# Twelve of rwkv's 58 half pieces per layer turned by TensorE and ScalarE, not by VectorE

## Chip, core and metric

One NeuronCore of a Trainium2 chip runs the whole program, two layers of a small diffusion backbone, in float32. The metric is the device time of one execution in microseconds. The kernel before took 3650.5 us (median of 3 runs, 3636.51 to 3654.89).

## What is computed

Each layer has three token mixers (attention, rwkv, a short convolution) behind one projection, and a feed-forward part, PEER, that picks experts by product keys. Two pieces of the reference matter here.

```python
def rwkv_scan(r, w, k, v, a, b, s0, reverse):
    def step(s, inp):
        r_t, w_t, k_t, v_t, a_t, b_t = inp
        sa = jnp.einsum('bhij,bhj->bhi', s, a_t)
        s = s * w_t[:, :, None, :] + sa[..., None] * b_t[:, :, None, :] + v_t[..., None] * k_t[:, :, None, :]
        return s, jnp.einsum('bhij,bhj->bhi', s, r_t)
    s_fin, ys = lax.scan(step, s0.astype(jnp.float32), xs, reverse=reverse)

def peer_ffn(h, wq, subkeys, u_tab, v_tab):
    ...
        act = jax.nn.gelu(jnp.einsum('thkd,td->thk', u_tab[e], xt))
        return jnp.einsum('thk,thkd->td', g * act, v_tab[e])
```

The scan runs forwards and backwards over 384 tokens; the 16,384 rows of `u_tab` (1024 numbers each, per layer) are gathered by the experts that the tokens picked. The kernel gets `u_tab` transposed, and must have it as rows in memory before the experts stage of each layer.

## The kernel before

**Stages.** Per layer: project, attention, rwkv, output, scoring, experts, finish; each is a block of five engine programs written out by hand, with semaphores between them and a barrier at its end. PSUM is eight banks, handed round in the order of a list, `turns`: the n-th product set of a stage uses bank n mod 8 and waits until the set eight places ahead of it was read out.

**The turning of `u`.** A layer's `u` comes as 128 half pieces of 128 x 1024 (512 KB). POOL loads them, four buffers deep (`rows_load`, L264). VectorE turns each in 32 x 32 squares (`rows_turn`, L277, the instruction on L287); SP stores each with four DMAs of 128 KB, whose access patterns put the squares in place (`rows_move`, L301, DMA on L310), from four places. A load waits for the turn of the piece four ahead (`rows_fetch`, L291), a turn waits for its load and for the stores of the piece four ahead. How many pieces are turned at which point of VectorE's program is set by the `TURN_` constants: 30 in project, 22 in attention, 58 in rwkv, 18 in output and scoring. All other work of the stages goes on around them, and in VectorE's program the turns stand in line with it.

**rwkv** (`rwkv`, L837). Opening: the key norm (`kk2`), decays and rates, the gate and the transposes of v (`vT`). Two turns stand in VectorE's program behind the product that feeds the key norm (L1033). Then six gram sets, one turn behind each. Then, for each of two directions `d`: the inverse of a triangular matrix in `N_LEVELS` = 6 levels, three turns behind each of five; ten turns (`TURN_CHUNKS`, L1141); then

- TensorE makes GW, H, EF and QZ, six sets each (L1313 to L1348), ScalarE reads out GW and H (L1010 to L1018), VectorE reads out EF (L1147 to L1151) and QZ (L1158 to L1162), only after its ten turns;
- VectorE copies the first state (L1167), and the scan begins: five steps of two groups, TensorE's products on L1368 and L1370, VectorE's update of the state on L1180 and of y on L1184. In the first direction the gram sets of the second stand between the steps.

At the end come three sums over heads, `bonus`, `mean`, `var` (TensorE L1383), ScalarE's square root (L1022), and VectorE's reciprocal and last products (L1215 to L1225). SP loads the output weights (4 x 1 MB) once the second direction's QZ sets are done, and stores the states.

Of the kernel before, what the change touches and what calls it, by code (L numbers as in the profile page):

```python
# [36 lines left out]
TURN_KEYS, TURN_GRAMS, TURN_LEVEL, TURN_CHUNKS, TURN_OUT, TURN_Q = 2, 1, 3, 10, 4, 6  # L37
# [238 lines left out]

def rows_turn(c, dve, count):  # L277
# [3 lines left out]
    for m in range(r.by_dve, min(r.by_dve + count, r.end)):  # L281
        dve.wait_ge(c.rows_came[m % ROWS_IN], 16 * (m // ROWS_IN + 1))
        if m >= ROWS_OUT:
            dve.wait_ge(c.rows_kept[m % ROWS_OUT], 16 * QUADS * (m // ROWS_OUT))
        out = r.turned[:, m % ROWS_OUT, :].rearrange("p (e k n) -> p k e n", e=QUADS, k=KD)
        came = r.came_in[:, m % ROWS_IN, :].rearrange("p (k e n) -> p k e n", e=QUADS, k=KD)
        c.nc.vector.transpose(out, came).then_inc(c.rows_turned, 1)  # L287
    r.by_dve = min(r.by_dve + count, r.end)


def rows_fetch(c, pool, count):  # L291
# [3 lines left out]
    for m in range(r.by_pool, min(r.by_pool + count, r.end - ROWS_IN)):  # L295
        pool.wait_ge(c.rows_turned, m + 1)
# [4 lines left out]
def rows_move(c, sp, count):  # L301
# [535 lines left out]
def rwkv(c, l, pT, mixT, tables):  # L837
# [4 lines left out]
    turns += [("gate", g) for g in range(2)] + [("vT", g) for g in range(2)]  # L842
    GH = [(g, hh) for g in range(2) for hh in range(2)]
# [9 lines left out]
    for d in range(2):  # L853
# [6 lines left out]
        for n, (s_, step) in enumerate(scans):  # L860
            turns += [("scan", d, s_, step, g) for g in range(2)]
            if d == 0:
                turns += gram_turns(1, *GT[n])
        if d == 0:
            turns += gram_turns(1, *GT[len(scans)])
    turns += [(n, g) for n in ("bonus", "mean", "var") for g in range(2)]

    with ExitStack() as ctx:
        s = Stage(c, ctx, f"rwkv{l}", turns, ["zeroed", "states_in", "squashed", "sigmoids", "kk2_in", "kk_root",
                                          "vdone", "exps_asked", "exps", "chunk_ops", "levelled", "seeded",  # L870
                                          "states", "state_out", "sums_in", "centred", "var_root", "adone"])
# [43 lines left out]
        with nc.Block(no_gpsimd_drain=True) as block:  # L915

            @block.sync
            def _(sp):
# [6 lines left out]
                rows_move(c, sp, TURN_KEYS + len(GT) * TURN_GRAMS)  # L925
                for d in range(2):
# [1177 lines left out]
```

## Time and profile before

| what | value |
|---|---|
| median of the runs | 3650.5 us |
| the profiled execution's own time | 3652.74 us |
| its span, first to last instruction | 3650.9 us |
| PE busy, share of the span | 2604.0 us, 71% |
| DVE busy | 2189.7 us, 60% |
| ACT busy | 674.4 us, 18% |
| POOL busy | 1751.9 us, 48% |
| mean granted TensorE clock | 0.89 |
| mean memory traffic | 330 GB/s |

PE is TensorE, PEld its weight loads, DVE VectorE, ACT ScalarE; times are microseconds from the span's start unless marked ns. A row of a timeline gives start and length, the engine, the kernel's line, the operation, out<-in, the count of records (a float32 product has two, a transpose one), and in brackets the idle time before it with what ended it. A row of a window gives the stretch and its length, then the busy time of PE, PEld, DVE, ACT and POOL with the records, then the granted TensorE clock (1.00 is 2.4 GHz, 0.50 is 1.2), the DMA engines' busy share and GB/s.

rwkv takes from 309 to 595 in layer 0 and from 2114 to 2401 in layer 1.

### The profile page before, as it was taken

The page shows a single profiled execution, that of the slowest core. Times are in us where ns is not written, and L with a number is a line of the kernel's source. Part 1 is how long each engine was busy: PE and PEld are TensorE (multiplying, and loading weights), DVE is VectorE, ACT ScalarE, POOL GpSimd, SP SyncE. Part 2 cuts the span into 40 slices and gives each one's busy share as a digit, 9 for nine tenths or more (in the row PEclk, how much of TensorE's full clock was granted, in tenths as well). Part 3 has the DMA queues.
Part 4 walks back from the last instruction along what each step waited for, and adds up shares of the span by engine and source line. Part 5 has one row for each costly group of instructions (what it writes and reads, how often), then busy time and mean ns, then how long its engine had stood idle before and what let it go on. Part 6 is the DMA issues. An engine that isn't in the chain of part 4 may idle for free. (4 is left out here: it accounts for less than half of the span.)

```text
span 3650.9 us, 32823 instructions
## 1 busy us (share of the span) xinstructions
PE 2604.0 (71%) x10294; PEld 1469.0 (40%) x10294; DVE 2189.7 (60%) x4600; ACT 674.4 (18%) x1888; POOL 1751.9 (48%) x1834
## 2 busy tenths in 40 slices
PE   4853886836677888888759458858367777777775
PEld 2842785822222333333229337758122222222221
DVE  1568776897544444445455787778875454544445
ACT  1313121311111111111122231113111111111111
POOL 0021110027777777777731311100377777777774
PEclk7866887979999999999989668879699999999998
DMA  9896977649999999999979867964599999999996
GB/s 353 320 304 191 307 232 251 223 154 348 356 380 387 411 410 410 411 410 409 409 297 355 277 204 253 314 217 151 203 346 391 409 409 409 409 407 405 409 408 268
DMA packets 434046, 1206.40 MB, mean 330 GB/s; under 512 B 51658, under 2 KB 185290, under 8 KB 421842
## 3 DMA queue, kind: packets, MB, share of 16 engines
q0 software_dynamic: 258048, 939.64, 67.2%
q1 hardware_dynamic: 174228, 258.27, 20.3%
q10 hardware_dynamic: 1600, 6.39, 0.5%
q8 instruction: 86, 1.41, 0.2%
q14 instruction: 84, 0.69, 0.1%
HBM read 1061.47 MB, written 142.64 MB: 330 GB/s over the span
## 5 line engine op out<-in xcount | busy, mean ns | idle before, releaser
L1888 PE MATMUL acc<-exp_v_in,exp_diag 128*128 128x512 f32 x3072 | 1517.4, 624 | 574.0 <-ACT exp_diag L1857 504.6
L1757 DVE CUSTOM_DVE_ANT_0 exp_u_in<-exp_u_in,h_tok 128x1024 f32<-128x1024 f32 x768 | 940.8, 1226 | 1002.2 <-DMA exp_u_in<-u_rows,exp_eid 1001.0
L1888 PEld LDWEIGHTS acc<-exp_v_in,exp_diag 128*128 128x128 f32 x3072 | 541.0, 193 | 1538.9 <-DMA exp_v_in<-in_v,exp_eid 985.9
L1712 POOL DMA_INDIRECT exp_u_in<-u_rows,exp_eid x768 | 747.0, 973 | 475.8 <-issue 228.3
L1712 POOL DMA_INDIRECT exp_v_in<-in_v,exp_eid x768 | 831.1, 1082 | 234.3 <-issue 145.8
L267 POOL DMA_DIRECT2D rows<-in_u x256 | 135.7, 530 | 1140.1 <-DVE rows L287 1078.7
L287 DVE STREAM_TRANSPOSE rows<-rows 128x1024 f32<-128x1024 f32 x256 | 310.3, 1232 | 205.2 <-DMA u_rows<-rows 182.9
L1866 ACT ACTIVATE exp_gel<-exp_dot 128x2 f32<-128x2 f32 x384 | 78.1, 203 | 1730.3 <-DVE exp_dot L1757 1730.2
L1857 ACT ACTIVATE exp_diag<-ident,exp_w 128x128 f32<-128x128 f32 x768 | 260.0, 386 | 0.4 <-PE acc L1888 0.2
L562 PE MATMUL project_bank<-project_hs,project_ws 128*128 128x384 f32 x960 | 176.8, 346 | 30.8 <-DVE project_hs L550 21.3
L562 PEld LDWEIGHTS project_bank<-project_hs,project_ws 128*128 128x128 f32 x960 | 174.2, 196 | 33.4 <-DVE project_hs L550 22.0
L562 PE MATMUL score_bank<-score_xs,score_ws 128*128 128x384 f32 x768 | 144.4, 344 | 14.0 <-DVE score_ws L525 7.7
L562 PEld LDWEIGHTS score_bank<-score_xs,score_ws 128*128 128x128 f32 x768 | 135.3, 192 | 16.3 <-DVE score_ws L525 9.7
L1480 PE MATMUL output_bank<-output_ws,output_hs 128*128 128x256 f32 x576 | 76.8, 299 | 36.0 <-DVE output_hs L550 36.0
L1480 PEld LDWEIGHTS output_bank<-output_ws,output_hs 128*128 128x128 f32 x576 | 75.8, 208 | 37.1 <-issue 37.1
L1291 PE MATMUL rwkv_bank<-rwkv_Dm,rwkv_Ak 128*128 128x128 f32 x480 | 72.8, 308 | 21.8 <-DVE rwkv_Ak L1109 21.6
L163 PE MATMUL exp_bank<-ring,cond_silu 128*2 128x256 f32 x384 | 86.8, 379 | 0.0
L1291 PEld LDWEIGHTS rwkv_bank<-rwkv_Dm,rwkv_Ak 128*128 128x128 f32 x480 | 65.7, 216 | 28.3 <-DVE rwkv_Ak L1109 27.9
L1010 ACT COPY rwkv_Ym<-rwkv_bank 128x384 f32<-128x384 f32 x80 | 38.3, 479 | 187.0 <-PE rwkv_bank L1291 187.0
L1303 PE MATMUL rwkv_bank<-rwkv_DT,rwkv_Ym 128*128 128x128 f32 x480 | 64.7, 275 | 0.0
L1757 DVE DVE_READ_ACCUMULATOR2_ANT exp_dot<- 128x1 f32 x768 | 63.6, 83 | 0.0
L1748 DVE TENSOR_TENSOR exp_w<-exp_gel,exp_share 128x2 f32<-128x2 f32 x384 | 60.2, 157 | 0.4 <-ACT exp_gel L1866 0.4
(295 smaller groups left out, 2499.8 us busy)
## 6 DMA issues: line engine op xcount, KB each, us to landing
rows<-in_u POOLq DMA_DIRECT2D x256, 512.0 KB, 6.8
u_rows<-rows SPq DMA_DIRECT2D x1024, 128.0 KB, 5.9
ring<-in_w_ada SPq DMA_DIRECT2D x48, 1024.0 KB, 7.9
ring<-in_w_in SPq DMA_DIRECT2D x20, 1024.0 KB, 9.1
ring<-in_wq SPq DMA_DIRECT2D x16, 1024.0 KB, 7.0
exp_u_in<-u_rows,exp_eid POOLq DMA_INDIRECT x768, 7.9
exp_v_in<-in_v,exp_eid POOLq DMA_INDIRECT x768, 7.9
ring<-in_w_out SPq DMA_DIRECT2D x8, 1024.0 KB, 10.0
```

The costliest lines, as they stand in the source:

```text
L163: ins = c.nc.tensor.matmul(out, c.silu[:, k, :], w[:, k, :], start=False, stop=(k == KD - 1))
L267: eng.dma_start(c.rows.came_in[:, m % ROWS_IN, :], c.dram["u"][m // NK, j // 2, :, (j % 2) * D:(j % 2 + 1) * D]).then_inc(c.rows_came[m % ...
L287: c.nc.vector.transpose(out, came).then_inc(c.rows_turned, 1)
L562: ins = c.nc.tensor.matmul(s.bank[b][:, 0:TOK], w[:, a, n % 2, k, :], hs[:, v, k, :], start=(k == 0 and i == 0), stop=(k == KD - 1 and i = ...
L1291: ins = mm(bank[b][:, tile_cols(t)], Ak[:, g, hh, t, :], Dm[:, g, hh, t, :], start=True, stop=True)
L1303: ins = mm(bank[b][:, tile_cols(t)], *((Dt, Yt) if name == "invX" else (Yt, Dt)), start=True, stop=True)
L1480: ins = nc.tensor.matmul(bank[b][:, 0:NW], hs[:, v, k, t * P:(t + 1) * P], w[:, a, k, :], start=(k == 0 and i == 0), stop=(k == KD - 1 and ...
L1712: nc.gpsimd.indirect_dma_start(into, None, rows, bass.IndirectOffsetOnAxis(eid[:, t, k:k + 1], 0)).then_inc(landed, 16)
L1757: V.tensor_tensor_reduce(u_of(n), u_of(n), h_tok[:, t, :], 1.0, 0.0, ALU.mult, ALU.add, dot[:, j % 8, n % G:n % G + 1]).then_inc(S["dots"], 1)
L1857: nc.scalar.activation(diag[:, n % DIAGS, :], c.ident[:, :], ACT.Identity, scale=w[:, j % 8, n % G:n % G + 1]).then_inc(S["diag_done"], 1)
L1866: nc.scalar.activation(gel[:, j % 8, :], dot[:, j % 8, :], ACT.Gelu_apprx_tanh).then_inc(S["gelu_done"], 1)
L1888: ins = nc.tensor.matmul(acc[2 * t + h][:, :], diag[:, n % DIAGS, :], v_of(n)[:, 512 * h:512 * h + 512], start=(k == 0), stop=(k == ST - 1))
```

## The change

Twelve of the 58 pieces of a layer in rwkv are turned by TensorE, in eight transposes of 128 x 128 into two banks (`rows_transpose`), and read out by ScalarE with two copies (`rows_evict`): the first four of the stage, and its last eight. A piece so turned lies as whole rows and is stored with one DMA, not four. The ten turns behind each inverse become five. The two turns behind the key norm go; VectorE's `rows_turn` there only steps over the first four pieces. Of the last eight, four are turned between the steps of the second direction's scan, two between the products `mean` and `var`, two behind `var`; ScalarE reads these out behind the copies of H, the last two behind its square root. POOL's and SP's waits for such a piece go by ScalarE's read-out (`rows_done`), and SP stores the last eight at its program's end. The number of pieces per stage stays: 4 + 46 + 8.

```diff
-TURN_KEYS, TURN_GRAMS, TURN_LEVEL, TURN_CHUNKS, TURN_OUT, TURN_Q = 2, 1, 3, 10, 4, 6
+TURN_GRAMS, TURN_LEVEL, TURN_CHUNKS, TURN_OUT, TURN_Q = 1, 3, 5, 4, 6
+
+PE_FIRST, PE_SCANS, PE_LAST = 4, 4, 4
+BEFORE_RWKV = 10 * TURN_PROJECT + TURN_OPENING + TILES * (TURN_SCORES + 4 * TURN_VALUES)
+BEFORE_SCANS = BEFORE_RWKV + PE_FIRST + 2 * TILES * TURN_GRAMS + 2 * ((N_LEVELS - 1) * TURN_LEVEL + TURN_CHUNKS)
+BY_PE = tuple(range(BEFORE_RWKV, BEFORE_RWKV + PE_FIRST)) + tuple(range(BEFORE_SCANS, BEFORE_SCANS + PE_SCANS + PE_LAST))
...
+def rows_done(c, m):
+    if by_pe(m):
+        b, r = c.rows.stage.steps.at("rowsT", m % NK, 1)
+        return c.rows.stage.free[b], r + 1
+    return c.rows_turned, sum(not by_pe(n) for n in range(m + 1))
...
+def rows_transpose(c, s, pe, m):
+    pe.wait_ge(c.rows_came[m % ROWS_IN], 16 * (m // ROWS_IN + 1))
+    for h in range(2):
+        b, r = s.steps.at("rowsT", m % NK, h)
+        pe.wait_ge(s.free[b], r)
+        for k in range(4 * h, 4 * h + 4):
+            ins = c.nc.tensor.transpose(s.bank[b][:, (k % 4) * P:(k % 4 + 1) * P],
+                                        c.rows.came_in[:, m % ROWS_IN, k * P:(k + 1) * P], c.ident[:, :])
+        ins.then_inc(s.full[b], 1)
...
+def rows_evict(c, s, act, m):
+    rows_place_free(c, act, m)
+    for h in range(2):
+        b, r = s.steps.at("rowsT", m % NK, h)
+        act.wait_ge(s.full[b], r + 1)
+        out = c.rows.turned[:, m % ROWS_OUT, :].rearrange("p (q k n) -> p k q n", q=QUADS, k=KD)[:, 4 * h:4 * h + 4]
+        c.nc.scalar.copy(out, s.bank[b][:, :].rearrange("p (k q n) -> p k q n", k=4, q=QUADS)).then_inc(s.free[b], 1)
...
 def rows_fetch(c, pool, count):
...
-        pool.wait_ge(c.rows_turned, m + 1)
+        pool.wait_ge(*rows_done(c, m))
         rows_load(c, pool, m + ROWS_IN)
...
 def rows_move(c, sp, count):
...
+        if by_pe(m):
+            sp.dma_start(c.u_rows[m // 2, :, m % 2, :], place).then_inc(kept, 16)
+            continue
...
+                    if d == 1:
+                        rows_move(c, sp, PE_SCANS + PE_LAST)
                     sp.wait_ge(S["states"], 64 * (d + 1))
...
                 exps(0)
+                for m in range(PE_FIRST):
+                    rows_evict(c, s, act, l * NK + BEFORE_RWKV + m)
...
+                for m in range(in_scans, at_last + PE_LAST // 2):
+                    rows_evict(c, s, act, m)
                 for g in range(2):
                     b, r = at("var", g)
                     act.wait_ge(free[b], r + 1)
                 nc.scalar.activation(t_exc, t_exc, ACT.Sqrt).then_inc(S["var_root"], 1)
+                for m in range(at_last + PE_LAST // 2, at_last + PE_LAST):
+                    rows_evict(c, s, act, m)
...
-                rows_turn(c, dve, TURN_KEYS)
+                rows_turn(c, dve, PE_FIRST)
...
                     ins.then_inc(full[b], 1)
+                for m in range(PE_FIRST):
+                    rows_transpose(c, s, pe, l * NK + BEFORE_RWKV + m)
                 for g in range(2):
                     pe.wait_ge(free[at("vT", g)[0]], at("vT", g)[1] + 1)
...
                         if d == 0:
                             grams(1, *GT[n])
+                        elif n < PE_SCANS:
+                            rows_transpose(c, s, pe, in_scans + n)
...
                     if name == "var":
+                        for m in range(at_last, at_last + PE_LAST // 2):
+                            rows_transpose(c, s, pe, m)
                         pe.wait_ge(S["centred"], 1)
...
+                for m in range(at_last + PE_LAST // 2, at_last + PE_LAST):
+                    rows_transpose(c, s, pe, m)
```

`rows_place_free` is the wait for the stores of the piece four ahead, counted in one or four DMAs. Pieces are numbered 0 to 127 in a layer: 52 to 55 and 102 to 109 are TensorE's.

Behind the last level of an inverse VectorE's program, which read (rwkv_ET is the first of the EF results):

```order
L287 STREAM_TRANSPOSE rows<-rows 128x8x4x32 x3
L1136 TENSOR_TENSOR rwkv_DT<-rwkv_DT,rwkv_bank 128x384 x4
L287 STREAM_TRANSPOSE rows<-rows 128x8x4x32 x10
L1147 TENSOR_TENSOR rwkv_ET<-rwkv_bank,rwkv_headones 128x256
L1149 TENSOR_TENSOR rwkv_ET<-rwkv_ET,ident 128x256
```

now reads:

```order
L316 STREAM_TRANSPOSE rows<-rows 128x8x4x32 x3
L1207 TENSOR_TENSOR rwkv_DT<-rwkv_DT,rwkv_bank 128x384 x4
L316 STREAM_TRANSPOSE rows<-rows 128x8x4x32 x5
L1218 TENSOR_TENSOR rwkv_ET<-rwkv_bank,rwkv_headones 128x256
L1220 TENSOR_TENSOR rwkv_ET<-rwkv_ET,ident 128x256
```

The turns in one line went from ten to five; nothing else moved there. TensorE's program from the second direction's fourth scan step to the stage's end (the new `rows` rows are the transposes; headones is the matrix of the sums over heads) now reads:

```order
L1442 MATMUL rwkv_bank<-rwkv_Ak,rwkv_Dm 128x64
L1444 MATMUL rwkv_bank<-rwkv_Dm,rwkv_ET 128x128
L1442 MATMUL rwkv_bank<-rwkv_Ak,rwkv_Dm 128x64
L1444 MATMUL rwkv_bank<-rwkv_Dm,rwkv_ET 128x128
L328 MATMUL rwkv_bank<-ident,rows 128x128 x8
L1442 MATMUL rwkv_bank<-rwkv_Ak,rwkv_Dm 128x64 x2
L1461 MATMUL rwkv_bank<-pT,rwkv_headones 128x384 x2
L1461 MATMUL rwkv_bank<-rwkv_y,rwkv_headones 128x384 x2
L328 MATMUL rwkv_bank<-ident,rows 128x128 x16
L1461 MATMUL rwkv_bank<-pT,rwkv_headones 128x384 x2
L328 MATMUL rwkv_bank<-ident,rows 128x128 x16
```

Before, the rows without `rows` stood alone, in the same order. SP's program at the same place, from the last turned pieces on, now reads:

```order
L366 DMA u_rows<-rows 32x4x256 x80
L153 DMA ring<-in_w_out 128x2048 x4
L1000 DMA out_new_state_T<-rwkv_Dm 64x64 x4
L361 DMA u_rows<-rows 128x1024 x8
L978 UNCONDITIONAL_BRANCH
```

Here 100 stores stood ahead of the output weights, and none behind them; now eight stores, of a whole piece each, stand behind the weights and the states.

## Rows read from the trace of the kernel before

**Rows 1.** Page, part 5, VectorE's turns: count | busy, mean ns | idle before.
```profile
L287 DVE STREAM_TRANSPOSE rows<-rows 128x1024 f32<-128x1024 f32 x256 | 310.3, 1232 | 205.2 <-DMA u_rows<-rows 182.9
```

**Rows 2.** Timeline of VectorE, layer 0, first direction: start, us, instruction, idle before.
```profile
445.87 0.39 DVE L1147 TENSOR_TENSOR rwkv_ET<-rwkv_bank,rwkv_headones 128x256 f32<-128x256 f32 x1
...
456.06 0.36 DVE L1167 COPY rwkv_Dm<-rwkv_Ym 128x128 f32<-128x128 f32 x2
```

**Rows 3.** Timeline of TensorE in the same stretch.
```profile
433.67 0.60 PE L1333 MATMUL rwkv_bank<-rwkv_BK_tok,ring 128*128 128x256 f32 x2
...
440.39 0.44 PE L1344 MATMUL rwkv_bank<-ring 128*64 128x128 f32 x4
...
441.10 0.44 PE L1344 MATMUL rwkv_bank<-ring 128*64 128x128 f32 x4
```

**Rows 4.** Timelines of VectorE and TensorE, the other three ends.
```profile
552.32 0.44 PE L1344 MATMUL rwkv_bank<-ring 128*64 128x128 f32 x4
...
564.61 0.36 DVE L1167 COPY rwkv_Dm<-rwkv_Ym 128x128 f32<-128x128 f32 x2
...
2248.48 0.44 PE L1344 MATMUL rwkv_bank<-ring 128*64 128x128 f32 x4
...
2260.43 0.36 DVE L1167 COPY rwkv_Dm<-rwkv_Ym 128x128 f32<-128x128 f32 x2
...
2344.49 1.25 DVE L287 STREAM_TRANSPOSE rows<-rows 128x1024 f32<-128x1024 f32 x1 [1.31 <-DMA u_rows<-rows]
...
2355.05 0.44 PE L1344 MATMUL rwkv_bank<-ring 128*64 128x128 f32 x4
...
2369.15 0.37 DVE L1167 COPY rwkv_Dm<-rwkv_Ym 128x128 f32<-128x128 f32 x2
```

**Rows 5.** Windows in the scans, by engine, then clock, DMA share, GB/s.
```profile
456.53:461.00 4.47, 4.47 (x19) 3.49 (x20) 0.96 (x4) 0.89 (x3) 0.00 (x0) 0.52 0.02 5
461.00:463.49 2.49, 2.49 (x22) 1.96 (x20) 2.07 (x6) 0.89 (x3) 0.00 (x0) 1.00 0.00 0
565.07:572.88 7.81, 7.33 (x36) 6.71 (x36) 4.17 (x18) 0.00 (x0) 0.00 (x0) 0.68 0.99 415
2369.62:2378.39 8.77, 8.35 (x36) 7.95 (x36) 4.19 (x18) 0.00 (x0) 0.00 (x0) 0.50 0.94 385
```

**Rows 6.** Transposes elsewhere (windows, timeline of TensorE) and a copy (ScalarE's groups).
```profile
98.00:99.00 1.00, 1.00 (x7) 1.00 (x6) 1.00 (x4) 0.86 (x3) 0.00 (x0) 0.52 1.04 389
99.00:100.00 1.00, 0.81 (x8) 0.57 (x6) 0.93 (x4) 1.00 (x4) 0.00 (x0) 1.00 0.82 332
...
95.11 4.70 PE L578 MATMUL begin_bank<-ident,begin_x 128*128 128x128 f32 x24
...
291.58 1.53 PE L795 MATMUL att_bank<-ident,att_prob 128*128 128x128 f32 x12 [3.19 <-DVE att_prob L749]
...
L1575 ACT COPY h_tok<-score_bank 128x512 f32<-128x512 f32 x12 | 6.0, 598 | 0.0
```

**Rows 7.** Timelines, closing sums of layer 0: TensorE, ScalarE, VectorE.
```profile
581.39 1.56 PE L1383 MATMUL rwkv_bank<-pT,rwkv_headones 128*128 128x384 f32 x4 [1.71 <-DVE pT L1208]
...
583.62 1.28 ACT L1022 ACT_TABLE_LOAD   x1 [40.67 <-DVE pT L1212]
...
593.67 0.96 DVE L1225 TENSOR_TENSOR mixT<-rwkv_y,rwkv_gate 128x768 f32<-128x768 f32 x1
```

**Rows 8.** Page, part 6, transfers: count, KB, us to landing; one window.
```profile
rows<-in_u POOLq DMA_DIRECT2D x256, 512.0 KB, 6.8
u_rows<-rows SPq DMA_DIRECT2D x1024, 128.0 KB, 5.9
...
ring<-in_w_out SPq DMA_DIRECT2D x8, 1024.0 KB, 10.0
...
582.00:595.00 13.00, 0.95 (x3) 0.20 (x2) 9.81 (x8) 2.12 (x2) 0.00 (x0) 0.70 0.00 0
```

**Rows 9.** Timeline of TensorE, opening of layer 0.
```profile
336.73 0.88 PE L1262 MATMUL rwkv_bank<-ident,hT 128*128 128x128 f32 x3 [10.41 <-DVE hT L1077]
```

More of the change, by code:

```diff
@@ L274, in rows_begin, with by_pe, stores_of, rows_place_free @@
         rows_load(c, eng, m)
+def by_pe(m):
+    return m % NK in BY_PE
+def stores_of(m):
+    return 1 if by_pe(m) else QUADS
+def rows_done(c, m):
[3 more added lines that the diff above has]
+    return c.rows_turned, sum(not by_pe(n) for n in range(m + 1))
+def rows_place_free(c, eng, m):
+    if m >= ROWS_OUT:
+        eng.wait_ge(c.rows_kept[m % ROWS_OUT], 16 * sum(stores_of(n) for n in range(m % ROWS_OUT, m, ROWS_OUT)))
 def rows_turn(c, dve, count):
@@ L281, in rows_turn @@
     for m in range(r.by_dve, min(r.by_dve + count, r.end)):
+        if by_pe(m):
+            continue
         dve.wait_ge(c.rows_came[m % ROWS_IN], 16 * (m // ROWS_IN + 1))
[L283 to L284 removed]
+        rows_place_free(c, dve, m)
         out = r.turned[:, m % ROWS_OUT, :].rearrange("p (e k n) -> p k e n", e=QUADS, k=KD)
@@ L305, in rows_move @@
     for m in range(r.by_sp, min(r.by_sp + count, r.end)):
-        sp.wait_ge(c.rows_turned, m + 1)
-        turned = r.turned[:, m % ROWS_OUT, :].rearrange("p (e n) -> p e n", e=QUADS)
-        kept = c.u_rows[m // 2, :, m % 2, :].rearrange("(e i) (q n) -> q i e n", e=QUADS, q=QUADS)
+        sp.wait_ge(*rows_done(c, m))
+        place, kept = r.turned[:, m % ROWS_OUT, :], c.rows_kept[m % ROWS_OUT]
+        if by_pe(m):
+            sp.dma_start(c.u_rows[m // 2, :, m % 2, :], place).then_inc(kept, 16)
+            continue
+        turned = place.rearrange("p (e n) -> p e n", e=QUADS)
+        rows = c.u_rows[m // 2, :, m % 2, :].rearrange("(e i) (q n) -> q i e n", e=QUADS, q=QUADS)
         for q in range(QUADS):
-            sp.dma_start(kept[q], turned[q * SQUARE:(q + 1) * SQUARE]).then_inc(c.rows_kept[m % ROWS_OUT], 16)
+            sp.dma_start(rows[q], turned[q * SQUARE:(q + 1) * SQUARE]).then_inc(kept, 16)
     r.by_sp = min(r.by_sp + count, r.end)
@@ L316, in rows_end @@
     for i in range(ROWS_OUT):
-        sp.wait_ge(c.rows_kept[i], 16 * QUADS * len(range(i, c.rows.end, ROWS_OUT)))
+        sp.wait_ge(c.rows_kept[i], 16 * sum(stores_of(n) for n in range(i, c.rows.end, ROWS_OUT)))
 def begin(c):
@@ L842, in rwkv @@
     turns += [("gate", g) for g in range(2)] + [("vT", g) for g in range(2)]
+    piece_turns = lambda first, count: [("rowsT", m, h) for m in range(first, first + count) for h in range(2)]
+    turns += piece_turns(BEFORE_RWKV, PE_FIRST)
+    in_scans, at_last = l * NK + BEFORE_SCANS, l * NK + BEFORE_SCANS + PE_SCANS
     GH = [(g, hh) for g in range(2) for hh in range(2)]
@@ L863, in rwkv @@
                 turns += gram_turns(1, *GT[n])
+            elif n < PE_SCANS:
+                turns += piece_turns(BEFORE_SCANS + n, 1)
         if d == 0:
             turns += gram_turns(1, *GT[len(scans)])
-    turns += [(n, g) for n in ("bonus", "mean", "var") for g in range(2)]
+    turns += [(n, g) for n in ("bonus", "mean") for g in range(2)] + piece_turns(BEFORE_SCANS + PE_SCANS, PE_LAST // 2)
+    turns += [("var", g) for g in range(2)] + piece_turns(BEFORE_SCANS + PE_SCANS + PE_LAST // 2, PE_LAST // 2)
     with ExitStack() as ctx:
@@ L871, in rwkv @@
                                           "states", "state_out", "sums_in", "centred", "var_root", "adone"])
+        c.rows.stage = s
         at, bank, full, free, S = s.steps.at, s.bank, s.full, s.free, s.named
@@ L924, in _ @@
                                      dram["state_T"][l, d, h]).then_inc(S["states_in"], 16)
-                rows_move(c, sp, TURN_KEYS + len(GT) * TURN_GRAMS)
+                rows_move(c, sp, PE_FIRST + len(GT) * TURN_GRAMS)
                 for d in range(2):
@@ L944, in _ @@
                 nc.gpsimd.memset(BK_tok[:, :, :, :, :, :], 0.0).then_inc(S["zeroed"], 1)
-                rows_fetch(c, pool, TURN_KEYS + len(GT) * TURN_GRAMS + 2 * ((N_LEVELS - 1) * TURN_LEVEL + TURN_CHUNKS))
+                rows_fetch(c, pool, at_last + PE_LAST - c.rows.by_pool)
             @block.scalar
@@ L1225, in _ @@
                 nc.vector.tensor_tensor(mixT[:, 4:6, :], y[:, :, :], gate[:, :, :], ALU.mult)
+                rows_turn(c, dve, PE_SCANS + PE_LAST)
             @block.tensor
@@ L1373, in _ @@
                             grams(1, *GT[n])
+                        elif n < PE_SCANS:
+                            rows_transpose(c, s, pe, in_scans + n)
                     if d == 0:
```

## The prediction

> **What bounds the kernel now.** I read the page's groups first. VectorE's 256 turns are its second largest group, 1.23 us each, and of the 205.2 us in which VectorE stood idle before them 182.9 ended with a store of a turned piece [rows 1]: a turn waits for its place, and the place for the memory. Whether that costs time is settled by the stage, so I then took the timelines of VectorE and TensorE behind an inverse. In layer 0, first direction, VectorE comes out of its ten turns at 445.87 and only then takes the first of the six EF results; the copy of the first state, with which the scan can begin, starts at 456.06 [rows 2]. TensorE had begun the second EF set at 433.67, so the first was ready then, 12 us before VectorE looked at it, and its first two QZ sets ran at 440.39 and 441.10, after which all eight banks were taken [rows 3]. So in this stretch the chain runs through the turns, not through TensorE; the other three ends look alike [rows 4]. Third, the scans: here TensorE and VectorE hand over to each other and neither has slack [rows 5]. Last, transposes and copies elsewhere in the kernel [rows 6], the closing sums [rows 7], and the transfers [rows 8].
>
> **The change, term by term.** The sum is made against the profiled execution, 3652.7 us, which is 2.2 us above the median of the runs (3650.5).
>
> *Five turns fewer behind each inverse* (the gain). With five turns VectorE must be free before the first EF set is there. The closest case is layer 1, second direction: the fifth turn begins at 2344.49 and is over 1.25 later, at 2345.7 [rows 4], and the first EF set is there one run of five sets (440.39 - 433.67 = 6.7 us [rows 3]) ahead of the QZ start of 2355.05 [rows 4], at 2348.3. So from there TensorE sets the pace: EF as now, then six QZ sets of 0.71 us (441.10 - 440.39), no longer held up by full banks, and at most one more 0.71 for VectorE's last pair: QZ start + 5.0. That moves the first-state copy from 456.06 to 445.4, from 564.61 to 557.3, from 2260.43 to 2253.5 and from 2369.15 to 2360.0 [rows 2 to 4]: 10.7 + 7.3 + 6.9 + 9.1 = **34.0 us** gained. Twenty turns and their waits leave VectorE here, but only these 34 us lie on the chain; TensorE's own EF and QZ are late next.
>
> *Scans of the first direction.* Nothing is edited here, but TensorE now waits some 1 us for VectorE ahead of them, today for all but the first pair of VectorE's EF and QZ work. Today the first step takes 4.47 us and the next, with the same work, 2.49: the granted clock is 0.52 in the first (1.2 GHz, but for its end) and 1.00 in the second (2.4) [rows 5]. Between 0 and 2.0 per layer; I take half, **2 us** gained in both layers.
>
> *Scans of the second direction, four pieces.* Behind each of the first four steps stand eight transposes. Twelve in a row at the high clock take 1.53 us, so eight take 1.0; at 24 in 4.70, nearly all at the low clock, eight take 1.6 [rows 6]. TensorE issues in order, so the next step's products queue behind them. Against that, VectorE's two updates of the step run meanwhile, and at the high clock the scan itself is shorter. The scans take 7.8 and 8.8 us today [rows 5]. Bounds per layer: 0, if the clock pays for it, and 6.4, if four times 1.6 comes on top. I take 2, nearer the low end, because TensorE comes into these scans from dense products: **4 us** lost.
>
> *Closing sums, four pieces.* Two pieces, 16 transposes, 2.0 us, go into the 1.71 us that TensorE idles before the variance product [rows 7]: 0.3 late, or 1.4 at the low clock. ScalarE's four copies of them (0.60 each, the row of the same shape [rows 6]) stand ahead of its square root, and each copy waits for its piece's place: bounds 0 and 4 per layer, taken 1: **2 us** lost. The last two pieces lie behind the root, under VectorE's reciprocal and closing products: from the root's table load at 583.62 to the last product's end at 594.6 are 11 us [rows 7]; without that cover they would cost 2.4.
>
> *Opening, four pieces.* 32 transposes are 6.3 us at the low clock, in a stretch where TensorE idles 10.4 [rows 9]. VectorE loses two turns ahead of the key norm, which may gain up to 2.5 per layer if it stood on the path; ScalarE's eight copies, 4.8, push back its token copies, which could cost 1. I take **0**. POOL asks for the next pieces now when ScalarE has copied one, not when VectorE has turned one; a load lands in 6.8 [rows 8], and VectorE's next turn stands behind gram products that TensorE starts at 336.73 at the earliest [rows 9], so this too has cover.
>
> *Transfers.* Nothing is added in bytes; a piece turned by TensorE is stored with one DMA in place of four, so SP's issue shrinks. But eight pieces per layer move past the loads of the output weights: 8 loads and 8 stores, 8.4 MB, some 20 us at the rate of those weights (4.2 MB in 10.0 [rows 8]). SP has all eight stores behind those weights and behind the state's stores. From the earlier QZ end to the stage's end there are some 33 us (in layer 0 some 557 to 590), of which the weights take 10: it just fits, the last of it into time in which no transfer runs today [rows 8]. Taken **0**; up to 4 per layer lost, where the first loads of the output stage queue behind the last pieces.
>
> Sum: -34.0 - 2 + 4 + 2 = -30.0, so 3652.7 - 30 = **3622 us**, 0.8% under the median shown. A measurement of this kernel can tell some 0.5% (18 us) from no change.
>
> **Rule against trace.** The 24 transposes with which the program's first stage ends (95.11 to 99.8) begin at the low clock, 0.52 still in the slice from 98, and in that from 99, with nothing but transposes on TensorE since 95.11, the clock is granted in full, 1.00 [rows 6]. So here transposes do raise the clock, and the scans filled with them should stay at 2.4 GHz. The Trainium skill, "TensorE: Matmul & The Clock Gate", section "PE-mode transpose", says the opposite: that transposes don't count as busy work and the full clock doesn't engage for them. By that rule the first rival below would be the likeliest; the trace speaks against it, at one place.
>
> **Rivals.**
> 1. *The transposes keep the scans cold.* TensorE stays at 1.2 GHz through the scans and sums of the second direction: 6.4 in place of 2 per layer, 1.4 more at the sums, and nothing gained at the first direction's scans: -34 + 12.8 + 2.8 + 2 = -16, 3636 us. For it: layer 1's scans run today at 0.50 throughout, though TensorE's records fill 8.35 of 8.77 us [rows 5]. Against it: the slice above. Chance 0.14. (This is what the rule of the skill's page would do here.)
> 2. *The transfers give part of it back.* The eight moved pieces don't fit before the stage's end; the output stage, where VectorE already waits for its own loads, starts them later: 6 to 8 per layer, -30 + 14 = -16, 3636 us. For it: 30 of 33 us. Against it: for 13 us at the end of the stage no transfer runs today [rows 8]. Chance 0.13.
> 3. *Slower: TensorE and ScalarE stand in line for the last pieces.* The place is the variance product and the square root. Piece 106 (the fifth of the eight) can be loaded only when 102 has been copied, and copied only when 102's store has landed, which sits in SP's queue behind 10 us of weights. If its load and store then go one after the other for 106 and 107, the root comes twice 6.8 + 5.9 [rows 8] = 25 us late in each layer: 3652.7 - 30 + 50 = 3673. It decides from 15 us per layer on. Against it: the scans and sums, which last 19 us today up to the root, run in the same time as those loads and stores. Chance 0.04.
> 4. *The turns still end too late.* If places come free 3 us later than today, VectorE, not TensorE, sets the start of EF; with 2.6 us of slack at the closest end this costs 1 to 2 us, within the forecast's range. That the edit doesn't do what it says can be left out: the order of instructions shows five turns, not ten, at all four ends.
>
> **How the numbers follow.** The forecast (3610 to 3632, as the taken values move to their near bounds) has 0.69. All gains together and no loss give -34 - 4 - 5 = -43, 3610, and some 6 us less if the runs come out at the low end of today's: 3604. Rivals 1 and 2 together with the upper bounds reach 3640. So 3604 to 3640 leaves out rival 3 and the joint of 1 and 2. Faster by over 0.5% means under 3632: nearly all of the forecast and a third of rivals 1 and 2, 0.77; within 0.5% the rest of these, 0.19; slower 0.04.
>
> **What would show it.** Behind each inverse five turns, then VectorE idle until TensorE's first EF set, and the QZ sets following without a gap: if VectorE's idle time there ends with a store, the first term is wrong. The first-state copy should come 7 to 11 us sooner after the inverse. In the second direction's scans the step should take about 1.9 to 2.1 us with the clock at 1.00; 3.4 with 0.50 means rival 1. The root's table load should follow the first-state copy by 18 to 24 us (19.0 today, 564.61 to 583.62); 34 or more is rival 3. VectorE's wait for loads in the output stage, if longer than today's, is rival 2. Wrong as a whole would be a stretch behind the inverse that is shorter, and a stage that isn't.

## The result and the profile after

The changed kernel took 3608.0 us (median of 8 runs, 3596.2 to 3617.6) where the kernel before took 3636.3 (8 runs, 3628.3 to 3654.9): ratio 0.9907, 95% interval 0.9888 to 0.9925, so 25 to 41 us faster. The profiled execution took 3596.2 us, its span is 3594.4; that is 56.6 under the profiled execution of before, more than any comparison of runs gives. The starts of VectorE's instructions tell where that lies, and so does a second profile of each kernel, taken with the experiments below (us; "turns" runs from the first of VectorE's last four updates in an inverse to the copy of the first state, "scan, levels" from there to the last update of the second inverse, "scan" to the end of the second direction's scans, "sums" on to the reciprocal; both layers added):

| part | before | before, 2nd | after | after, 2nd | forecast |
|---|---|---|---|---|---|
| opening, first inverse | 212.1 | 212.5 | 213.2 | 213.5 | 0 |
| turns, four ends | 158.3 | 161.8 | 119.8 | 123.3 | -34 |
| scan, levels (first direction) | 139.3 | 140.4 | 134.2 | 133.6 | -2 |
| scan (second direction) | 17.7 | 16.0 | 19.9 | 17.0 | +4 |
| sums | 26.0 | 23.3 | 26.3 | 32.1 | +2 |
| reciprocal to the end | 15.8 | 15.8 | 15.8 | 15.8 | 0 |
| rwkv, both layers | 569.2 | 569.9 | 529.1 | 535.3 | -30 |
| experts, layer 0 | 1070.6 | 1054.9 | 1054.9 | 1056.7 | 0 |

rwkv is 40.1 us shorter by the first pair of profiles, 34.6 by the second. The other 16 us of the first pair are the experts of layer 0, which nothing touched: the same kernel took 1070.6 us there in one execution and 1054.9 in another.

VectorE's timeline behind the four inverses after the change, the last turn and the first EF result of each:

```profile
431.11 1.25 DVE L316 STREAM_TRANSPOSE rows<-rows 128x1024 f32<-128x1024 f32 x1 [1.39 <-DMA u_rows<-rows]
435.84 0.42 DVE L1218 TENSOR_TENSOR rwkv_ET<-rwkv_bank,rwkv_headones 128x256 f32<-128x256 f32 x1 [3.48 <-PE rwkv_bank L1411]
...
529.45 1.25 DVE L316 STREAM_TRANSPOSE rows<-rows 128x1024 f32<-128x1024 f32 x1 [0.83 <-DMA u_rows<-rows]
534.07 0.42 DVE L1218 TENSOR_TENSOR rwkv_ET<-rwkv_bank,rwkv_headones 128x256 f32<-128x256 f32 x1 [3.37 <-PE rwkv_bank L1411]
...
2210.48 0.42 DVE L1218 TENSOR_TENSOR rwkv_ET<-rwkv_bank,rwkv_headones 128x256 f32<-128x256 f32 x1 [6.84 <-PE rwkv_bank L1411]
...
2302.82 2.64 DVE L316 STREAM_TRANSPOSE rows<-rows 128x1024 f32<-128x1024 f32 x2 [1.10 <-DMA u_rows<-rows]
2305.38 0.39 DVE L1218 TENSOR_TENSOR rwkv_ET<-rwkv_bank,rwkv_headones 128x256 f32<-128x256 f32 x1
```

At three ends VectorE's idle time now ends with TensorE, where before it came straight out of a turn [rows 2]: the chain has changed sides. At the fourth the turns still end last, and no idle time stands before the EF result. In the second profile after, all four waits end with TensorE (6.64, 3.56, 4.93 and 3.73 us).

The windows that answer to [rows 5], from the kernel after: the eight us ahead of the first scan, its first 4 us, both scans of the second direction, and the way from their end to the squares:

```profile
440.08:448.08 8.00, 7.56 (x99) 7.10 (x98) 7.40 (x27) 0.00 (x0) 0.00 (x0) 1.00 0.01 2
448.08:452.08 4.00, 3.54 (x28) 3.04 (x29) 2.21 (x9) 0.89 (x3) 0.00 (x0) 1.00 0.00 0
545.63:553.75 8.12, 7.70 (x68) 7.59 (x68) 4.09 (x19) 4.29 (x8) 1.59 (x3) 1.00 0.96 368
553.75:558.50 4.75, 3.20 (x11) 1.80 (x12) 3.38 (x7) 0.00 (x0) 0.53 (x1) 1.00 0.99 375
...
2315.98:2327.00 11.02, 10.61 (x68) 10.50 (x68) 4.19 (x18) 4.39 (x8) 1.58 (x3) 0.72 1.00 401
```

The same stretches in the kernel before: the eight us ahead of the first scan, its first 4 us, and the way to the squares in layer 0:

```profile
448.06:456.06 8.00, 3.96 (x44) 3.27 (x40) 7.86 (x30) 0.00 (x0) 0.00 (x0) 0.71 0.57 195
456.53:460.53 4.00, 4.00 (x17) 3.49 (x19) 0.96 (x4) 0.89 (x3) 0.00 (x0) 0.50 0.02 6
572.99:580.38 7.39, 5.49 (x8) 2.52 (x8) 3.38 (x7) 0.00 (x0) 0.00 (x0) 0.54 0.06 19
```

TensorE works 7.56 of the last 8 us before the first scan, at 1.00 (2.4 GHz); before, 3.96 of 8.00 at a mean of 0.71, and 0.50 (1.2 GHz) in the scan's first 4 us. The fourth end shows the other case: there TensorE stood idle 3.92 us before the scan, which began at the low clock, and in TensorE's timeline the transposes between the steps become faster on the way:

```profile
2316.03 0.66 PE L1442 MATMUL rwkv_bank<-rwkv_Ak,rwkv_s_init 128*128 128x64 f32 x2 [3.92 <-DVE rwkv_Dm L1238]
...
2317.87 1.91 PE L328 MATMUL rwkv_bank<-ident,rows 128*128 128x128 f32 x8
...
2321.29 1.43 PE L328 MATMUL rwkv_bank<-ident,rows 128*128 128x128 f32 x8
...
2323.44 1.04 PE L328 MATMUL rwkv_bank<-ident,rows 128*128 128x128 f32 x8
```

The closing sums of layer 0, TensorE, then ScalarE, then VectorE:

```profile
558.14 1.09 PE L328 MATMUL rwkv_bank<-ident,rows 128*128 128x128 f32 x8 [0.34 <-DMA rows<-in_u]
561.21 1.97 PE L328 MATMUL rwkv_bank<-ident,rows 128*128 128x128 f32 x8 [1.98 <-DMA rows<-in_u]
562.97 2.07 PE L1461 MATMUL rwkv_bank<-pT,rwkv_headones 128*128 128x384 f32 x4
...
565.25 1.07 ACT L340 COPY rows<-rwkv_bank 128x512 f32<-128x512 f32 x2 [11.54 <-DMA u_rows<-rows]
566.50 1.07 ACT L340 COPY rows<-rwkv_bank 128x512 f32<-128x512 f32 x2 [0.18 <-DMA u_rows<-rows]
567.59 1.28 ACT L1091 ACT_TABLE_LOAD   x1
...
564.44 1.20 DVE L1283 TENSOR_SCALAR pT<-rwkv_bank 128x384 f32<-128x384 f32 x2 [4.98 <-PE rwkv_bank L1461]
569.76 4.95 DVE L1286 RECIPROCAL pT<-pT 128x768 f32<-128x768 f32 x1 [4.12 <-ACT pT L1091]
```

TensorE stands 1.98 us before piece 107, which is still being loaded, and the variance product queues behind it; then ScalarE has to wait for the stores of 102 and 103 before it may read out 106 and 107, and only then comes the root. VectorE waits 4.98 and 4.12 us, where the kernel before had 1.00 and 2.25:

```profile
582.34 1.20 DVE L1212 TENSOR_SCALAR pT<-rwkv_bank 128x384 f32<-128x384 f32 x2 [1.00 <-PE rwkv_bank L1383]
585.79 4.95 DVE L1215 RECIPROCAL pT<-pT 128x768 f32<-128x768 f32 x1 [2.25 <-ACT pT L1022]
```

In the page after, the turns and the stores now read:

```profile
L316 DVE STREAM_TRANSPOSE rows<-rows 128x1024 f32<-128x1024 f32 x232 | 280.7, 1230 | 168.9 <-DMA u_rows<-rows 147.8
...
u_rows<-rows SPq DMA_DIRECT2D x928, 128.0 KB, 6.0
...
u_rows<-rows SPq DMA_DIRECT2D x24, 512.0 KB, 8.0
```

### The profile page after: what moved, and what is told of

It is laid out like the page before. It is cut to its first block and busy times, and to the rows that moved or that the text cites. A ratio compares the mean times of both kernels' runs of the same rounds, so it can differ in the third digit from the quotient of the medians.

```text
span 3594.4 us, 33183 instructions
## 1 busy us (share of the span) xinstructions
PE 2595.3 (72%) x10486; PEld 1468.0 (41%) x10486; DVE 2162.2 (60%) x4576; ACT 698.6 (19%) x1936; POOL 1734.6 (48%) x1834
## 3 DMA queue, kind: packets, MB, share of 16 engines
q10 hardware_dynamic: 1600, 6.39, 0.5%
## 5 line engine op out<-in xcount | busy, mean ns | idle before, releaser
L1792 POOL DMA_INDIRECT exp_u_in<-u_rows,exp_eid x768 | 757.1, 986 | 475.4 <-issue 228.6
L1792 POOL DMA_INDIRECT exp_v_in<-in_v,exp_eid x768 | 803.7, 1047 | 234.2 <-issue 155.2
L316 DVE STREAM_TRANSPOSE rows<-rows 128x1024 f32<-128x1024 f32 x232 | 280.7, 1230 | 168.9 <-DMA u_rows<-rows 147.8
L618 PEld LDWEIGHTS project_bank<-project_hs,project_ws 128*128 128x128 f32 x960 | 172.0, 194 | 35.4 <-DVE project_hs L606 23.3
L1560 PEld LDWEIGHTS output_bank<-output_ws,output_hs 128*128 128x128 f32 x576 | 74.9, 206 | 32.1 <-issue 32.1
```

The lines of the kernel that those rows point to most:

```text
L618: ins = c.nc.tensor.matmul(s.bank[b][:, 0:TOK], w[:, a, n % 2, k, :], hs[:, v, k, :], start=(k == 0 and i == 0), stop=(k == KD - 1 and i = ...
L1560: ins = nc.tensor.matmul(bank[b][:, 0:NW], hs[:, v, k, t * P:(t + 1) * P], w[:, a, k, :], start=(k == 0 and i == 0), stop=(k == KD - 1 and ...
L1792: nc.gpsimd.indirect_dma_start(into, None, rows, bass.IndirectOffsetOnAxis(eid[:, t, k:k + 1], 0)).then_inc(landed, 16)
```

## Experiments

**The opening alone.** Nine turns behind each inverse.

```diff
-TURN_GRAMS, TURN_LEVEL, TURN_CHUNKS, TURN_OUT, TURN_Q = 1, 3, 5, 4, 6
+TURN_GRAMS, TURN_LEVEL, TURN_CHUNKS, TURN_OUT, TURN_Q = 1, 3, 9, 4, 6
-PE_FIRST, PE_SCANS, PE_LAST = 4, 4, 4
+PE_FIRST, PE_SCANS, PE_LAST = 4, 0, 0
```

> Only the opening is left of the change: four pieces by TensorE there, nine turns (not ten) behind each inverse, none in the scans or sums. If the gain comes from the turns behind the inverses, each turn taken away there is worth some 2.5 us as long as VectorE is later than TensorE's first EF set: 4 x 2.5 = 10 us off, near 3626 against 3636 for the kernel before, rwkv some 5 us shorter per layer, and the scans of the second direction and the sums as long as before (8.4 to 9.4 us and 7.4 us to the squares). If the gain comes from TensorE's higher clock between scans and sums, nothing is gained here. The experts stage of layer 0 took 1070.6 us in the profile before and 1054.9 in the one after: if that belongs to pieces stored as whole rows, it is between the two here; if it varies by itself, it has no relation to the edit.

Measured: 3633.7 against 3637.2 us, ratio 0.9987 (0.9970 to 1.0005); rwkv 562.1 us in both layers together, 7 to 8 under before, the four ends together 152.1 (before 158.3 and 161.8). That is short of the 10 us expected, and by time no change is shown. Opening and first inverse took 105.8 and 105.2: the four pieces there cost nothing. Scans 9.3 and 9.3 us, at 0.50:

```profile
565.54:574.47 8.93, 8.35 (x36) 7.98 (x36) 4.20 (x18) 0.00 (x0) 0.00 (x0) 0.50 0.91 373
```

So a turn less is worth 1.5 to 2.4 us an end here, and nothing of the clock comes with it. Experts of layer 0: 1062.3.

**Without the closing pieces.** Seven turns.

```diff
-TURN_GRAMS, TURN_LEVEL, TURN_CHUNKS, TURN_OUT, TURN_Q = 1, 3, 5, 4, 6
+TURN_GRAMS, TURN_LEVEL, TURN_CHUNKS, TURN_OUT, TURN_Q = 1, 3, 7, 4, 6
-PE_FIRST, PE_SCANS, PE_LAST = 4, 4, 4
+PE_FIRST, PE_SCANS, PE_LAST = 4, 4, 0
```

> The four pieces of the closing sums go back to VectorE: seven turns behind each inverse, four pieces in the scans, none in the sums. Two more turns take 5.4 us at each end, of which VectorE's idle time today (3.5, 3.4, 6.8 and 0 us) hides a part: 2 + 2 + 0 + 5.4 = 9 us lost. The sums of layer 0 are freed of their wait for loads (4.0 us at the variance product, 1.9 at the square root): 5 to 6 us gained. Together 3 to 4 us slower than the changed kernel, near 3612. If the turns no longer set the pace at all, it is 5 us faster than the changed kernel.

Measured: 3601.3 us, ratio 0.9902 (0.9871 to 0.9933), as the changed kernel within the interval; the 3612 expected was missed, the other side of the expectation fits better. The four ends took 126.5 us, 3 to 7 over five turns and 26 under nine: at the first end, with seven turns, the last one is over just as TensorE's first EF set is ready.

```profile
434.56 1.25 DVE L316 STREAM_TRANSPOSE rows<-rows 128x1024 f32<-128x1024 f32 x1 [2.71 <-DMA u_rows<-rows]
436.00 0.42 DVE L1218 TENSOR_TENSOR rwkv_ET<-rwkv_bank,rwkv_headones 128x256 f32<-128x256 f32 x1 [0.19 <-PE rwkv_bank L1411]
```

The idle time is 0.19 us, where five turns left 3.48. The variance came 1.96 us after the squares in both layers, and the root's wait was gone: the closing pieces cost the changed kernel 5.6 to 6.3 us wherever it waits for their loads, in layer 0 of its first profile and in both layers of its second.

**Without the pieces in the scans.** Eight behind them, two of these ahead of the variance.

```diff
-PE_FIRST, PE_SCANS, PE_LAST = 4, 4, 4
+PE_MID = 2
+PE_FIRST, PE_SCANS, PE_LAST = 4, 0, 8
...
-                for m in range(in_scans, at_last + PE_LAST // 2):
+                for m in range(in_scans, at_last + PE_MID):
```

(and `PE_MID` in place of `PE_LAST // 2` wherever that stood)

> Five turns as in the change, but the four pieces of the second direction's scans are moved behind the sums: two between mean and variance, six behind the square root. If the transposes raise the clock of the scans and sums, the scans take 8.4 (layer 0) and 9.4 us (layer 1) as before, not 8.5 and 11.4, at a clock of 0.5 to 0.7, and the way from the scan's end to the squares 7.4 us again, not 4.75: 0.5 to 2.5 us lost per layer. Two pieces before the variance are in their buffers long before, so layer 0's 4 us of waiting for loads go: together within 5 us of the changed kernel, 3604 to 3612. If the clock has nothing to do with the transposes, the sums take 4.75 us to the squares here too.

Measured: 3604.1 us, ratio 0.9907 (0.9882 to 0.9931). The second side of the expectation held, and more: the scans take 6.03 us and the way to the squares 4.75, both at 1.00, with no transpose ahead of TensorE's last product in them (the first piece is turned from 555.46 on, behind the product `mean`):

```profile
545.95:551.58 5.63, 4.94 (x36) 4.32 (x36) 3.98 (x18) 0.00 (x0) 0.00 (x0) 1.00 0.95 358
551.58:556.33 4.75, 3.55 (x16) 2.45 (x17) 3.38 (x7) 0.17 (x1) 0.00 (x0) 1.00 1.00 419
```

So the scans and sums need no transposes among them to be fast. TensorE stood idle for only 0.90 us ahead of these scans, 3.7 to 4.4 in the kernel before; that this is the cause, the run on the clock further down shows. Four transposed pieces cost a fast scan 8.5 - 6.0 = 2.5 us. rwkv fell to 516.0 us, 53 under before; but from its end to the first experts instruction there were 216.7 and 215.9 us where the kernel before has 207.4 and 206.8. TensorE takes up the last two pieces only when VectorE's last product of the stage is done (569.62 to 570.58), and VectorE waits 10.36 us in the output stage, 2.69 in the changed kernel (the two windows are the last transposes and the time right behind them):

```profile
565.64 3.85 PE L329 MATMUL rwkv_bank<-ident,rows 128*128 128x128 f32 x16 [5.00 <-DMA rows<-in_u]
570.96 3.83 PE L329 MATMUL rwkv_bank<-ident,rows 128*128 128x128 f32 x16 [1.47 <-DMA rows<-in_u]
...
570.96:574.79 3.83, 3.83 (x16) 3.13 (x16) 0.00 (x0) 1.76 (x3) 0.53 (x1) 0.50 1.03 372
575.20:578.60 3.40, 0.00 (x0) 0.00 (x0) 0.00 (x0) 0.22 (x1) 0.21 (x1) 1.00 1.03 384
...
580.94 2.29 DVE L582 TENSOR_TENSOR output_ws<-ring,output_ws 128x2048 fp32r<-128x2048 f32 x1 [10.36 <-ACT output_ws L575]
```

This is the overflow of the prediction's second rival, made to happen: 18 us go back. What the output stage waits for is not a load, though: ScalarE copies the last piece until 575.4 and begins the stage's first work at 579.00.

**All four closing pieces behind the root.**

```diff
-PE_FIRST, PE_SCANS, PE_LAST = 4, 4, 4
+PE_MID = 0
+PE_FIRST, PE_SCANS, PE_LAST = 4, 4, 4
```

> All of the last four pieces behind the square root, none between mean and variance. If in layer 0 the variance product waits for the load of the pieces before it and the root for their places, as the rows say, layer 0's stage is 5 to 6 us shorter and layer 1's the same: near 3602. If the last pieces then end after the stage's last product, the output stage gets that back: the same as the changed kernel, or up to 5 us slower.

Measured: 3603.1 us, ratio 0.9909 (0.9881 to 0.9937). Variance 1.97 us after the squares, root without a wait, rwkv 527.1 us; but 209.9 and 209.3 from there to the experts, some 2.5 us a layer given back. The late pieces cost about as much behind the root as in front of it once the stage is so short.

**Seven turns, no pieces in the scans, four in the sums.**

```diff
-TURN_GRAMS, TURN_LEVEL, TURN_CHUNKS, TURN_OUT, TURN_Q = 1, 3, 5, 4, 6
-PE_FIRST, PE_SCANS, PE_LAST = 4, 4, 4
+TURN_GRAMS, TURN_LEVEL, TURN_CHUNKS, TURN_OUT, TURN_Q = 1, 3, 7, 4, 6
+PE_FIRST, PE_SCANS, PE_LAST = 4, 0, 4
```

> A version from the readings so far: seven turns behind each inverse, four pieces at the opening, none in the scans, four in the sums (two between mean and variance, two behind the root). If seven turns end just when TensorE's first EF set is there, the stretch behind the inverse is as in the run without the closing pieces (31 to 33 us); if the eight transposes behind a scan step only lengthen it, the second direction's scans take 6.0 us, not 8.5; and since the pieces of the sums wait in their buffers, the variance product comes 1.96 us after the squares. rwkv near 262 us per layer, output and scoring as before: 46 us under the kernel before, near 3590, 5 us under the changed kernel. If the pieces spill into the output stage as in the run with eight pieces in the sums, up to 9 us per layer of that are given back: near 3605.

Measured: 3594.2 us, ratio 0.9881 (0.9859 to 0.9903). Scans 6.02 us, variance at 1.96 and 2.01, output as before (207.2 and 207.4). The four ends took 129.6 us, 3 more than in the run without the closing pieces. And in both layers the clock fell right behind the scans, and the way to the squares took 7.39 us, not 4.75; rwkv came to 530.7.

```profile
546.36:551.98 5.62, 4.94 (x36) 4.32 (x36) 3.98 (x19) 0.00 (x0) 0.00 (x0) 1.00 0.92 382
551.98:559.37 7.39, 6.20 (x15) 3.66 (x16) 3.38 (x7) 0.00 (x0) 0.00 (x0) 0.54 0.66 271
```

**The changed kernel and the kernel before, once more** (no edit).

> The changed kernel once more, beside the others on one chip. If the profile's 1054.9 us for the experts of layer 0 (1070.6 before) is chance, the ratio stays near 0.990 to 0.991 and the experts of layer 0 come out anywhere from 1054 to 1071; if it belongs to the change, they are 1055 to 1060 again. rwkv 264 to 267 us in each layer; the wait of layer 0 at the variance product (4 us) is there again if it belongs to the order of the loads and not to this one execution.

> The kernel before once more, for a second profile. If the experts of layer 0 vary by themselves, they take something other than 1070.6 us here, between 1054 and 1071; if they are slower in this kernel by its own doing, 1068 to 1073 again. rwkv 284 to 285 us in both layers.

Measured: the changed kernel 3603.5 us, ratio 0.9929 (0.9902 to 0.9957); the kernel before 3638.9 in its one execution. Their parts are in the table above: the wait at the sums came again (5.86 and 6.18 us to the variance), so it stands in three of the changed kernel's four sums; where it is missing (1.96, layer 1 of the first profile), the scan ahead of it had taken 3 us longer. The kernel before took 1054.9 us in the experts of layer 0 here, so its 1070.6 was chance. rwkv took 268.2 and 267.1 us after, a little over the 264 to 267 expected, and 282.8 and 287.1 before.

**The clock by itself.** The kernel before with transposes that nothing needs.

```diff
-                    pe.wait_ge(S["seeded"], 2 * (d + 1))
+                    sb, sr = at("scan", d, *scans[0], 0)
+                    pe.wait_ge(free[sb], sr)
                     for g, t in GT:
                         b, r = at("QZ", d, g, t)
                         pe.wait_ge(free[b], r + 1)
+                        for k in range(4):
+                            tr(bank[sb][:, 0:P], c.ident[:, :], c.ident[:, :])
+                    pe.wait_ge(S["seeded"], 2 * (d + 1))
```

> The kernel before, ten turns and all, with 24 idle transposes of the identity added on TensorE ahead of each scan, four behind each of VectorE's QZ results, into the bank that the scan takes first: extra work that nothing needs. If the clock alone explains what the changed kernel gained in scans and sums, and transposes keep it up, the first scan step takes 2.5 and not 4.5 us, the second direction's scans 6.0 and not 8.4 to 9.3, the sums to the squares 4.75 and not 7.4: 7 us per layer, near 3622 against 3636. If transposes do not raise the clock, the scans stay at 0.50 and begin up to 1 us later: 3636 to 3640.

Measured: 3631.6 us, ratio 0.9987 (0.9963 to 1.0010): by time nothing is shown. The trace shows more. Ahead of three of the four scans the 24 transposes, alone on TensorE, ran mostly at the low clock and ended at the high one (0.60 to 0.65 in the mean), and all four scans ran at 1.00 from their first product on. The first step of the first direction took 2.39 and 2.38 us (TensorE's first products at 461.18 and 463.57 in layer 0), where before it took 4.47; the second direction's scans took 5.4 us in both layers from the first product to VectorE's last update, where before they took 7.81 and 8.77 [rows 5].

```profile
457.15 4.20 PE L1358 MATMUL rwkv_bank<-ident 128*128 128x128 f32 x24 [2.17 <-DVE rwkv_y L1160]
...
457.15:461.18 4.03, 4.03 (x24) 4.03 (x25) 2.10 (x12) 0.00 (x0) 0.00 (x0) 0.65 0.02 4
461.18:465.18 4.00, 4.00 (x34) 3.30 (x34) 2.38 (x8) 0.98 (x4) 0.00 (x0) 1.00 0.01 2
...
565.67:569.99 4.32, 4.32 (x25) 4.32 (x25) 2.11 (x12) 0.00 (x0) 0.00 (x0) 0.60 0.99 382
569.99:575.49 5.50, 4.87 (x38) 4.21 (x36) 3.98 (x19) 0.00 (x0) 0.00 (x0) 1.00 1.00 421
575.49:582.87 7.38, 5.49 (x8) 2.52 (x8) 3.37 (x6) 0.00 (x0) 0.00 (x0) 0.54 0.08 26
...
2362.70:2368.19 5.49, 4.87 (x38) 4.21 (x36) 3.98 (x18) 0.00 (x0) 0.00 (x0) 1.00 1.01 424
```

What the clock gave, the transposes took: at the low clock they last 4.2 to 4.5 us, and layer 0's second scan began 2.57 us behind the copy of the first state, layer 1's 0.90, where before it was 0.46. From the copy on these scans took 8.06 and 6.39 us; the way to the squares was cold again in layer 0 (7.38 at 0.54) and took 5.12 in layer 1. rwkv came to 566.8 us, 2 to 3 under before. So TensorE's work ahead of a scan, be it of no use at all, is what makes the scan fast; as a gain it counts only if that work costs nothing itself.

**Two pieces right behind the last scan step, and seven turns once more.** The edit is shown against the run with seven turns, the times are against the kernel before.

```diff
-PE_FIRST, PE_SCANS, PE_LAST = 4, 0, 4
+PE_FIRST, PE_SCANS, PE_LAST = 4, 2, 2
...
-                        elif n < PE_SCANS:
-                            rows_transpose(c, s, pe, in_scans + n)
+                        elif n == len(scans) - 1:
+                            for m in range(in_scans, at_last):
+                                rows_transpose(c, s, pe, m)
```

(`PE_LAST` in place of `PE_LAST // 2`: the other two all ahead of the variance)

> Seven turns behind each inverse and the same number of pieces as in the run with seven turns, but two pieces are transposed right behind the last scan step, ahead of the first sum, and the other two between mean and variance; none behind the root. In the run with seven turns the clock was 0.54 between the scan's end and the squares, which took 7.39 us; wherever transposes stood in the scans it was 1.00 and 4.75. If transposes ahead of the sums keep the clock up, the scans take 6.0 and the way to the squares 4.75 to 5.3 here: 2 us less per layer, rwkv 262 to 264. If the clock falls by chance of the moment, 7.4 again, and the two pieces come 0.5 us on top.

> The kernel with seven turns and four pieces in the sums once more. If it is faster than the changed kernel, its ratio is again under 0.990 (0.988 the first time, against 0.9907 and 0.993 for the changed kernel); if that was chance, 0.990 to 0.993. Scans 6.0 us; the way to the squares 7.4 if that belongs to the kernel, 4.75 in one layer or both if it is chance.

Measured: 3598.4 us, ratio 0.9877 (0.9857 to 0.9898), and 3605.2, 0.9907 (0.9880 to 0.9933). With two pieces behind the scan rwkv took 525.2 us, 4 to 10 under the changed kernel; in layer 1 scan and sums were at 1.00 (6.02 and 4.76 us). In layer 0 they took 8.18 and 6.76 us, but there the clock fell some 1.3 us into the scan, 6 us before the two pieces behind it:

```profile
546.22:547.92 1.70, 1.25 (x11) 1.28 (x12) 0.78 (x6) 0.00 (x0) 0.00 (x0) 1.00 0.81 251
547.95:554.40 6.45, 6.29 (x30) 6.07 (x29) 3.65 (x18) 0.00 (x0) 0.00 (x0) 0.50 1.01 423
...
553.83 3.62 PE L328 MATMUL rwkv_bank<-ident,rows 128*128 128x128 f32 x16
```

The plain version had rwkv at 531.7, with 6.17 and 7.39 to the squares, so there the clock fell in all four sums of its two profiles. Whether transposes right behind a fast scan keep it rests on one layer: not shown. By rwkv's length the version with two pieces behind the scan is the shortest one that gives nothing back to the output stage; by time its interval overlaps that of the changed kernel (0.9888 to 0.9925), so that it is faster was not shown.

## Why the prediction was right, and where not

The direction held, and so did the first reason. The change was forecast at -30 us (0.8%) and is -34 (25 to 41) by the ratio, and 3608 lies inside 3604 to 3640. But 3622 is only 14 under the 3636 that the kernel before takes, less than half of what the ratio gives. The step that failed is the one that puts the sum against "the profiled execution, 3652.7 us": that execution had spent 15.7 us by chance in the experts of layer 0 (a second one took 3638.9 in all), and the median of three runs shown with it, 3650.5, was itself 13 to 14 over the medians of 8 runs (those three among them) and of 20 others (3636.3, 3637.2). The sum of differences was 4 us too small by the ratio, 5 to 10 by the profiles; the level that it was taken from was some 16 too high. That 3608 lies inside the range is in part luck: the range was laid from that level too.

Term by term, by the two pairs of profiles:

- *Five turns fewer*: -34 forecast, -38.5 found by either pair. The mechanism is as told: VectorE now waits for TensorE. Some 1.4 us of the difference are QZ's pace: the first-state copy comes 4.6 us behind the first QZ product, where 5.0 was taken. The rest is scatter of TensorE's own way there, which begins QZ 23.6 to 26.9 us behind the inverse in both kernels, once after 17.1 (the fourth end of the first profile after). That five was needed was not shown: the four ends took 119.8 to 127.6 us in the four profiles with five turns and 125.0 to 131.5 in the four with seven.
- *Scans of the first direction*: -2 forecast, -5.2 and -6.8 found (with the second inverse). This term was mis-sized: half of the first step's loss of 2.0 us was taken, and all of it came back in each layer, since the first step runs at 1.00 from its start where TensorE had been at work ahead of it; the other 1 to 3 us were not traced further.
- *Scans of the second direction*: +4 forecast, +2.2 and +1.0 found, as the sum of two larger things: up to 3.3 us a layer gained by the clock (9.34 to 6.03) and 2.5 lost to the transposes. The forecast's 2 per layer is near that loss, but was put against today's cold scan.
- *Sums*: +2 forecast, +0.3 and +8.8 found, again two things: 2.6 to 3.0 us a layer gained on the way to the squares (none in layer 0 of the second profile of before, where it was 4.75 already), and 5.6 to 6.3 lost where the products and the root wait for pieces 106 and 107. That wait is the third rival's mechanism, at its place, but a quarter of its price: the loads and stores overlap (ScalarE's copies behind the stores of 102 and 103 start at 565.25 and 566.50), and some 6 us a layer stays under the 15 from which it would decide.
- *Opening* 0: found within 1.1. *Transfers* 0: held for this placing (207.5 and 206.9 us to the experts, 207.4 and 206.8 before); the two runs with more pieces late gave 2.5 and 9 us a layer back, so it just fitted, as the text said.
- *Rival 1* fell. In three of the four scans of the two profiles the clock was 1.00 throughout, and a step took 1.76 us (TensorE's first products of the steps start at 547.53, 549.29 and 551.06); the step was named as 1.9 to 2.1. In the fourth the clock rose while transposes and products took turns. By itself that says little: in the kernel before it rises within layer 0's scan too (0.68 in the mean), without a transpose. What tells is the run on the clock, where 24 transposes alone took it from 0.50 to 1.00 ahead of three scans. The 16 late transposes behind the root in the run with eight late pieces did run at 0.50, 3.83 us for the 16; but from 575.20, right behind them, the clock was 1.00, and TensorE had done nothing but transposes since 558.9. The Trainium skill, "TensorE: Matmul & The Clock Gate", section "PE-mode transpose", has it that transposes don't engage the full clock. The traces here do not agree: 24 transposes alone, and 1.00 at their end.
- *What was to be seen*: the first-state copy came 9.4, 9.3, 6.9 and 13.0 us sooner after the inverse in the first pair of profiles (7 to 11 were named), and the root's table load 22.4 and 19.5 us behind it (18 to 24).

What stays open: why the clock between scan and squares falls in one execution and not in the other with the same instructions (4.75 us at 1.00 in layer 0 of the second profile of before, 7.39 in the first). No run here settles it.

## What to carry to other kernels

Before a sum is laid against a profiled execution, hold its long, untouched stages against a second execution or several runs: here 16 us of chance stood in one of them, half of the effect. When work is taken from a late engine, stop where its partner becomes the last one: from seven turns down to five the pieces taken away bought at most a few us and cost as much in the scans, the sums or the next stage. And a wait of TensorE is charged twice, once as a wait and once as slow steps behind it: count both when you remove one.

## What the runs showed of the hardware

The same scan of the second direction took 6.03 us at a granted clock of 1.00, 8.4 at 0.69 and 9.3 at 0.50. In the eleven profiles without idle transposes, 15 scans began after TensorE had stood idle for 3.4 to 4.4 us, and their first 4 us ran at 0.50 (one at 0.57); 29 began after 0.9 to 1.7 us, all at 1.00 but one (0.66). Transposes alone raised the clock: with 24 of them and nothing else on TensorE it went from 0.50 to 1.00 ahead of three scans. A turned piece stored in one DMA of 512 KB landed in 8.0 us (median); of four of 128 KB each landed in 6.0, but they are issued one behind the other, and a median of 8.8 us lies between the first issue and the last landing, so it was not shown that either frees the place sooner. And the experts stage of layer 0 took between 1054.9 and 1070.6 us in twelve profiles of kernels that all run the same instructions there.
